# The last expert products in another order, and three final norms on GpSimd

**Trace summary.** One profiled execution on the slowest core, in us unless ns is written; L12 is line 12 of the kernel. 1 busy time (PEld: TensorE's weight loads), 2 busy tenths in 40 slices (PEclk: granted clock), 3 DMA queues, 4 the chain that ended last, 5 costly groups with the idle time before them and its releaser, 6 DMA issues.

```text
span 1231.0 us, 21274 instructions
## 1 busy us (share of the span) xinstructions
PE 1177.3 (96%) x6126; PEld 1007.2 (82%) x6126; DVE 926.7 (75%) x1214; ACT 848.3 (69%) x1042; POOL 253.0 (21%) x262
## 2 busy tenths in 40 slices
PE   5999999988999999999999999999999999999984
PEld 5999999977888888887788888888888888888872
DVE  5657887457777777758898867555888888888876
ACT  5538889567566666646777756555778777877775
POOL 2130000010111111012333213222322322322420
PEclk9999999999999999999999999999999999999997
DMA  7241110363233323346999987878999999999988
GB/s 289 89 127 40 43 44 29 83 183 95 87 114 93 107 91 91 120 173 246 389 393 404 382 271 254 322 250 315 393 380 384 395 378 377 390 373 373 401 304 334
DMA packets 67687, 295.60 MB, mean 240 GB/s; under 512 B 12469, under 2 KB 23094, under 8 KB 43058
## 3 DMA queue, kind: packets, MB, share of 16 engines
q1 hardware_dynamic: 48626, 252.63, 52.3%
q0 software_dynamic: 19008, 42.31, 14.1%
HBM read 263.98 MB, written 38.14 MB: 245 GB/s over the span
## 4 chain that ended last, share of the span: by engine, by line
PE 65%; DMA 20%; DVE 7%; ACT 4%; issue 3%; SPq 1%; POOL 0%; DVEq 0%; ACTq 0%; POOLq 0%
PE ps L2294 16%; PE ps L736 16%; DMA raw_w_gate<-in_w_gate 15%; PE ps L1360 8%; PE ps L2342 8%; PE ps L1312 4%; PE ps L758 2%; DVE g_lo L2499 2%; PE ps L1277 2%; ACT g_hi L2392 2%; PE ps L1288 2%; DMA raw_w_up<-in_w_up 2%; PE ps L1338 1%; PE ps L2281 1%; DMA z_a<-h_dram,ix_a 1%
## 5 line engine op out<-in xcount | busy, mean ns | idle before, releaser
L2499 DVE TENSOR_TENSOR g_lo<-raw_w_gate,g_hi 128x2048 fp32r<-128x2048 f32 x64 | 145.2, 2289 | 41.3 <-ACT g_hi L2392 41.1
L2499 DVE TENSOR_TENSOR d_lo<-raw_w_down,d_hi 128x2048 fp32r<-128x2048 f32 x62 | 140.5, 2289 | 44.5 <-ACT d_hi L2392 44.5
L2499 DVE TENSOR_TENSOR u_lo<-raw_w_up,u_hi 128x2048 fp32r<-128x2048 f32 x64 | 144.1, 2286 | 5.6 <-ACT u_hi L2392 5.2
L2392 ACT ACTIVATE g_hi<-raw_w_gate 128x2048 fp32r<-128x2048 f32 x64 | 120.9, 1913 | 37.6 <-DMA raw_w_gate<-in_w_gate 32.1
L2392 ACT ACTIVATE u_hi<-raw_w_up 128x2048 fp32r<-128x2048 f32 x64 | 120.9, 1913 | 17.3 <-DMA raw_w_up<-in_w_up 17.1
L736 PE MATMUL ps<-h_hi,w_hi 128*128 128x432 f32 (+2 forms) x368 | 127.6, 347 | 0.6 <-DVE w_lo L581 0.6
L736 PE MATMUL ps<-h_lo,w_hi 128*128 128x432 f32 (+2 forms) x368 | 126.3, 343 | 0.0
L736 PE MATMUL ps<-h_hi,w_lo 128*128 128x432 f32 (+2 forms) x368 | 126.1, 343 | 0.0
L2392 ACT ACTIVATE d_hi<-raw_w_down 128x2048 fp32r<-128x2048 f32 x62 | 116.8, 1909 | 13.5 <-DMA raw_w_down<-in_w_down 13.5
L2342 PE MATMUL ps<-d_hi,hid_hi 128*128 128x512 f32 x272 | 111.5, 410 | 0.7 <-DVE hid_lo L2528 0.7
L2342 PE MATMUL ps<-d_lo,hid_hi 128*128 128x512 f32 x272 | 107.3, 395 | 0.0
(11 more groups left out here) (374 smaller groups left out, 2729.9 us busy)
## 6 DMA issues: line engine op xcount, KB each, us to landing
raw_w_gate<-in_w_gate SPq DMA_DIRECT2D x64, 1024.0 KB, 10.8
raw_w_up<-in_w_up SPq DMA_DIRECT2D x64, 1024.0 KB, 12.5
raw_w_down<-in_w_down SPq DMA_DIRECT2D x62, 1024.0 KB, 12.0
k_win<-k_dram POOLq DMA_DIRECT2D x20, 384.0 KB, 5.7
w_raw<-in_w_in SPq DMA_DIRECT2D x14, 512.0 KB, 4.0
xh<-in_x SPq DMA_DIRECT2D x10, 512.0 KB, 3.4
h_dram<-xh SPq DMA_DIRECT2D x10, 512.0 KB, 3.8
u_dram<-u SPq DMA_DIRECT2D x10, 512.0 KB, 4.9
```

Source lines behind the costliest of these rows:

```text
L2392: act.activation(hi[c][:, :], raw[c][:, :], ACT.Copy).then_inc(hi_done, 1)
L2499: dve.tensor_tensor(lo[c][:, :], raw[c][:, :], hi[c][:, :].bitcast(F32), ALU.subtract).then_inc(lo_done, 1)
```

**Timings so far.**

| what | before |
|---|---|
| time, median of 3 runs | 1232.2 us (1231.37 to 1234.94) |
| profiled execution, span | 1231.0 us |
| PE busy | 1177.3 us (96%) |
| DVE busy | 926.7 us (75%) |
| ACT busy | 848.3 us (69%) |
| POOL busy | 253.0 us (21%) |
| chain that ended last | PE 65%, DMA 20%, DVE 7%, ACT 4% |

**Reference program.**

```python
def run_block(args):                   
    tok, e = args
    xb = u_pad[tok]
    hid = jax.nn.silu(xb @ w_g[e]) * (xb @ w_u[e])
    return hid @ w_d[e]
...
h = h + hier_moe(rmsnorm(h, p['ln_ffn_g']), p)
...
return rmsnorm(h, ln_final_g)[:, N_META:]
```

**Change tried.** TensorE runs up (last) before down (last but one), and puts the turn of the last hidden activations between the two halves of that down product; the two matmuls with `same` come between the halves of the last one. The last product has its own tensors for the split activations and its own PSUM banks. VectorE splits the last-but-one activations before it makes the index tiles, and makes the last hidden activations earlier; it norms tile 9 and `z_a` after the sums of `z_b`. GpSimd adds `y` to `z_a` and norms the tiles 2, 5 and 8, in two passes each. Two counting semaphores that nothing waits on become one that is there already.

```diff
@@ tensors
+    l_h_hi = over("last_hid_hi", [P, FT, P], at["g_ffn"], F32R)
+    l_h_lo = over("last_hid_lo", [P, FT, P], at["v_tok"], F32R)
+    ps_last = ps[:, 0:2, :]
+    BY_POOL = (2, 5, 8)
@@ sync: the stores of the ten tiles, in order
-            sp.wait_ge(normed, b + 1)
+            if b in BY_POOL:
+                sp.wait_ge(pool_normed, 2 * BY_POOL.index(b) + 2)
+            else:
+                sp.wait_ge(normed, BY_DVE.index(b) + 1)
             sp.dma_start(out[b * P:(b + 1) * P, :], z[b]).then_inc(stored, 16)
@@ gpsimd
+        def norm(b):
+            pool.wait_ge(rstd_done, b + 1)
+            pool.tensor_scalar(z[b], z[b], rstd[:, b:b + 1], None, ALU.mult).then_inc(pool_normed, 1)
+            pool.wait_ge(pool_normed, 2 * BY_POOL.index(b) + 1)
+            pool.tensor_tensor(z[b], z[b], g_final[:, :], ALU.mult).then_inc(pool_normed, 1)
+
+        pool.wait_ge(g_in, 16)
+        norm(BY_POOL[0])
+        pool.wait_ge(a_in, 16)
+        pool.wait_ge(y_out, most + 2)
+        pool.tensor_tensor(z_a, z_a, y[:, :], ALU.add).then_inc(a_summed, 1)
+        for b in BY_POOL[1:]:
+            norm(b)
+
         pool.wait_ge(same_done, 3)
         pool.wait_ge(stored, 16 * NB)
@@ tensor
+        def down_half(c, out, x_hi, x_lo, his, los):
+            for k in range(KDN):
+                for i in range(2):
+                    cols = slice(k * D + i * BANK, k * D + (i + 1) * BANK)
+                    for j, (h, w) in enumerate(((x_hi, his), (x_hi, los), (x_lo, his))):
+                        mm = pe.matmul(out[:, i, :], h[:, c * KDN + k, :], w[c][:, cols],
+                                       start=(c == 0 and k == 0 and j == 0), stop=(c == 1 and k == KDN - 1 and j == 2))
+            mm.then_inc(d_used, 1)
+
+        def down(m, between=None):
+            pe.wait_ge(h_lo_done, m + 2)
+            pe.wait_ge(y_out, m + 1)
+            for c in range(2):
+                pe.wait_ge(d_lo_done, 2 * m + 1 + c)
+                down_half(c, ps_y, h_hi, h_lo, d_hi, d_lo)
+                if c == 0 and between:
+                    between()
...
         gate(most + 1)
         turn_hid(most)
+        up(most + 1)
         pe.wait_ge(rows_done, 2)
         pe.transpose(ps_rows, rows_b[:, :], ident[:, :]).then_inc(rows_turned, 1)
-        down(most, d_lo_done, 2 * most + 1, d_hi, d_lo)
-        up(most + 1)
+        down(most, lambda: turn_hid(most + 1))
+        pe.wait_ge(h_lo_done, most + 3)
+        pe.wait_ge(l_lo_done, 1)
+        down_half(0, ps_last, l_h_hi, l_h_lo, g_hi, g_lo)
         pe.wait_ge(same_done, 1)
         pe.wait_ge(y_out, most + 2)
         pe.wait_ge(x_lo_done, most + 2)
         same_rows(0)
-        turn_hid(most + 1)
         same_rows(1)
-        down(most + 1, l_lo_done, 1, g_hi, g_lo)
+        pe.wait_ge(l_lo_done, 2)
+        down_half(1, ps_last, l_h_hi, l_h_lo, g_hi, g_lo)
@@ scalar
+        hid_split(most + 1, l_h_hi)
         act.wait_ge(x_turned, most + 2)
-        for b in range(2):
+        square_z(0)
+        y_from_psum(most, ix_a)
+        for b in range(1, NB):
             square_z(b)
-        y_from_psum(most, ix_a)
-        for b in range(2, 5):
-            square_z(b)
-        hid_split(most + 1)
-        for b in range(5, NB):
-            square_z(b)
-        act.wait_ge(summed, 1)
+        act.wait_ge(a_summed, 1)
         square_of(NB, z_a)
-        act.wait_ge(summed, 3)
+        act.wait_ge(summed, 2)
         square_of(NB + 1, z_b)
@@ vector
+        def root(b):
             dve.wait_ge(rms_done, b + 1)
             dve.reciprocal(rstd[:, b:b + 1], rms[:, b:b + 1]).then_inc(rstd_done, 1)
+
+        def norm(b, rows):
+            root(b)
             dve.wait_ge(rstd_done, b + 1)
...
+        hid_split(most)
         dve.wait_ge(tail_listed, 2)
         dve.tensor_copy(rows_b[:, :], ix_b[:, 0:1].to_broadcast([P, P])).then_inc(rows_done, 1)
         dve.tensor_copy(row_a[:, :], ix_a[:, 0:1]).then_inc(rows_done, 1)
-        hid_split(most)
         last_down(0)
+        hidden(most + 1)
+        last_down(1)
...
+        hid_split(most + 1, l_h_hi, l_h_lo)
...
-        last_down(1)
         dve.wait_ge(g_in, 16)
-        for b in range(2):
-            norm(b, z[b])
-        dve.wait_ge(a_in, 16)
-        dve.wait_ge(y_out, most + 2)
-        dve.tensor_tensor(z_a, z_a, y[:, :], ALU.add).then_inc(summed, 1)
-        norm(2, z[2])
-        hidden(most + 1)
-        norm(3, z[3])
-        hid_split(most + 1)
-        for b in range(4, NB):
-            norm(b, z[b])
-        norm(NB, z_a)
+        for b in range(NB - 1):
+            root(b) if b in BY_POOL else norm(b, z[b])
...
         dve.tensor_tensor(z_b, z_b, ps_same.rearrange("p b c -> p (b c)"), ALU.add).then_inc(summed, 1)
-        dve.wait_ge(summed, 2)
+        dve.wait_ge(summed, 1)
         dve.wait_ge(d_used, 2 * most + 4)
-        dve.scalar_tensor_tensor(out=z_b, in0=ps_y[:, :, :].rearrange("p b c -> p (b c)"), scalar=ix_b[:, 1:2].bitcast(F32),
+        dve.scalar_tensor_tensor(out=z_b, in0=ps_last.rearrange("p b c -> p (b c)"), scalar=ix_b[:, 1:2].bitcast(F32),
                                  in1=z_b, op0=ALU.mult, op1=ALU.add).then_inc(summed, 1)
+        norm(NB - 1, z[NB - 1])
+        norm(NB, z_a)
         norm(NB + 1, z_b)
```

More of the change, by code:

```diff
@@ L1916, in _ @@
         run(dve, step)
-    return raws, raw_in, dict(y_done=y_done, y_read=y_read, u_out=u_out, u_done=u_done, h2_out=h2_out, listed=listed, r_lo_done=r_lo_done,
+    return raws, raw_in, dict(waited=waited, y_done=y_done, y_read=y_read, u_out=u_out, u_done=u_done, h2_out=h2_out, listed=listed, r_lo_done=r_lo_done,
                               logits_done=logits_done, u_t_out=u_t_out, first_listed=first_listed, picked=(picked, NB + 1),
@@ L2061, in experts @@
     ps_same = ps[:, 2:4, :]
-    waited = sem("e_waited")
-    waited_sp = sem("e_waited_sp")
+    ps_last = ps[:, 0:2, :]
+    waited = waited_sp = mixed["waited"]
     g_arrived, u_arrived, d_arrived = (raw_in[w] for w in ("w_gate", "w_up", "w_down"))
@@ L2094, in experts @@
     normed = sem("c_normed")
+    pool_normed = sem("c_pool_normed")
+    a_summed = sem("c_a_summed")
     stored = sem("c_stored")
@@ L2112, in experts @@
     downs = (raw_d, d_hi, d_lo, d_arrived, d_hi_done, d_lo_done, d_used)
+    BY_POOL = (2, 5, 8)
+    BY_DVE = tuple(b for b in range(NB) if b not in BY_POOL)
     def field(eng, n, c, top):
@@ L2252, in _ @@
             pool.indirect_dma_start(rows, None, h2_dram, bass.IndirectOffsetOnAxis(ap=ix[:, 0:1], axis=0)).then_inc(done, 16)
+        def norm(b):
[10 more added lines that the diff above has]
+            norm(b)
         pool.wait_ge(same_done, 3)
         pool.wait_ge(stored, 16 * NB)
-        pool.wait_ge(normed, NB + 1)
+        pool.wait_ge(normed, len(BY_DVE) + 1)
         pool.sem_inc(waited, 1)
@@ L2259, in _ @@
                                 bounds_check=REAL - 1, oob_is_err=False).then_inc(a_stored, 16)
-        pool.wait_ge(normed, NB + 2)
+        pool.wait_ge(normed, len(BY_DVE) + 2)
         pool.sem_inc(waited, 1)
@@ L2330, in turn_hid @@
             mm.then_inc(hid_turned, 1)
-        def down(m, ready, need, his, los):
+        def down_half(c, out, x_hi, x_lo, his, los):
[7 more added lines that the diff above has]
+        def down(m, between=None):
             pe.wait_ge(h_lo_done, m + 2)
@@ L2355, in _ @@
         turn_x(2)
-        down(0, d_lo_done, 1, d_hi, d_lo)
+        down(0)
         pe.wait_ge(table_in, 16)
@@ L2363, in _ @@
             turn_x(i + 3)
-            down(i + 1, d_lo_done, 2 * i + 3, d_hi, d_lo)
+            down(i + 1)
         def same_rows(i):
@@ L2415, in silu_of, with hid_split @@
             act.activation(silu[:, :], ps_g[:, :], ACT.Silu).then_inc(silu_done, 1)
-        def hid_split(m):
+        def hid_split(m, h_hi=h_hi):
             act.wait_ge(hid_turned, m + 1)
@@ L2524, in hidden, with hid_split @@
             dve.tensor_tensor(hid[:, :], ps_u[:, :], silu[:, :], ALU.mult).then_inc(hid_done, 1)
-        def hid_split(m):
+        def hid_split(m, h_hi=h_hi, h_lo=h_lo):
             dve.wait_ge(h_hi_done, m + 1)
@@ L2570, in last_down @@
             dve.tensor_tensor(g_lo[c][:, :], raw_g[c][:, :], g_hi[c][:, :].bitcast(F32), ALU.subtract).then_inc(l_lo_done, 1)
-        def norm(b, rows):
+        def root(b):
             dve.wait_ge(rms_done, b + 1)
             dve.reciprocal(rstd[:, b:b + 1], rms[:, b:b + 1]).then_inc(rstd_done, 1)
+        def norm(b, rows):
+            root(b)
             dve.wait_ge(rstd_done, b + 1)
```

**Predicted.** Bound taken: DMA engines, then the last plain store. Tenth norm at about 1218.2 us instead of 1219.3, then about 5.4 us store and 6.2 us to the end, gave about 1.2 us less: 1230.9 us, range 1228.7 to 1233.2.

**Effect.** The edit cost 0.55% of the run time.

The time rose: 1239.75 us, the median of 7 runs (1236.23 to 1244.84), against 1232.2 us before. The ratio to the kernel before, estimated from all runs of both kernels and not from the two medians, is 1.0055, 95% interval 1.0033 to 1.0078, so about 6.8 us slower. The profiled execution has a span of 1236.5 us.

The account below looks back on a forecast made before the run.

Parts of the forecast that it names:

- TensorE ended its last product 10 us earlier: At the end of the experts: the last down product, which ended near 1217 us, was to end some 10 us earlier.
- The sum: At the tenth plain store: its norm, landing and the rest to the end give about 1.2 us less, perhaps 2.5.
- the tenth norm: On VectorE, behind the two `z_b` passes: it was to end at about 1218.2 us instead of 1219.3.
- the scatters of `z_a` and `z_b` wait for the last plain store: On GpSimd: both scatters wait for all ten plain stores, so `z_b` done about 5 us earlier is only slack.
- the way to the slower side: GpSimd's two passes per tile take 3 to 4 us each, tile 8 is 3 us late, time about 1235; slower 0.09.
- that the engines stay full: At the last plain stores: the DMA engines stay full, so the last store needs about 5.4 us as before.
- The 5.4 us of the last store: From the tenth norm to the landing of its store: about 5.4 us as before (median 5.5).

**Why the prediction was wrong.**

The main cause: GpSimd needs 21.3 us for the three tiles and the sum into `z_a`, and the ten plain stores leave in the order of the tiles. While the store of a tile that GpSimd had not done headed the queue (19.2 us of waits), the DMA engines, which in the kernel before were full to the last plain store, had nothing to move for 7.3 us; the end came 6.9 us later. (The end, and the times below, are counted from the issue of the first read of the ten tiles.) With GpSimd's part put on the old kernel alone, the ratio to before was 1.0072; with that part undone and the new order of the products kept, 1.0001. With two tiles on GpSimd and their stores moved behind those that were ready, it was 1.0002, though each pass took as long: then hardly any DMA time was lost. In the five kernels that have the new order and work on GpSimd, the DMA time lost and what the end came later than with all norms on VectorE agree within 0.6 us (7.3 and 7.7 us in the changed kernel).

- *Right: the kernel is bound by its DMA engines there, and the new order of the products is off that path.* TensorE ended its last product 10 us earlier, as foretold. With all norms back on VectorE and the new order kept, the end came 0.8 us earlier in the profile and not at all in the timed runs (ratio 0.9982 to 1.0019). The sum had said 1.2 us, but that this is near is luck: it was to come from the tenth norm, 1.1 us earlier, and that norm came 0.3 us later; the last store was 0.7 us shorter and the rest to the end 0.4.
- *Right: the scatters of `z_a` and `z_b` wait for the last plain store.* In the changed kernel `z_b` was normed 1.1 us earlier than before (31.9 against 33.0 us, where 5 us had been expected), and the scatter of `z_a` still started only at 39.7 us, behind the store.
- *Wrong, and the step that failed: the sum went by tile 9 on VectorE and gave GpSimd's passes no price.* They were put into the way to the slower side, at 3 to 4 us each and with a chance of 0.09. They took 2.35 to 3.82 us, so that sentence was near in the size of a pass; but it made only tile 8 late, by 3 us. Seven passes on one engine are a chain of 21.3 us. It began when tile 2's root was there, at 12.6 us, and ended at 34.1 us, where in the kernel before the last of the ten norms had ended at 26.0. To be done when the sum had tile 9 normed, at 24.8 us, the seven passes would have had to take under 1.8 us each. The only row of GpSimd at this size in the trace of before was a memset of 0.95 us, which reads nothing; no row gave a price.
- *Wrong as well: that the engines stay full.* The 5.4 us of the last store were taken over from a full queue. In the changed kernel the engines ran dry twice, and the last store landed in 3.8 us. With two tiles on GpSimd and the stores still in the order of the tiles, 4.8 us of DMA time were still lost and 4.2 us of the loss stayed (ratio 1.0032); with three tiles and their stores last, the ratio was 1.0046, since GpSimd's last pass ended at 33.0 us. Neither the number of tiles nor the order of the stores is the cause by itself. Nor is a late tenth norm: with two tiles and their stores moved it came 2.7 us later than before, and the end did not.
- *In no term of the sum: the passes lengthen each other.* The sum into `z_a` took 2.35 us with VectorE held still and 3.31 us beside it; VectorE's norm of 1.28 us took up to 3.40. This is some 3.4 of GpSimd's 21.3 us, and not the main cause: the stretched passes were there too in the run that lost nothing.

The Trainium skill, "GPSIMD Engine Reference", section 3.1 ("Elementwise — side-by-side cycle accounting"), gives 4497 ns for an add of two inputs of 2048 float32 elements on GpSimd against 2293 ns on VectorE, from which one would estimate about 2.25 us for 1024. The trace agrees: 2.35 us for 1024 elements per row with VectorE still. The Trainium skill, same page, section 4.1 ("Engine selection"), says that GpSimd runs an operation of one input at roughly line rate. Here the trace disagrees: with VectorE still, the multiplication with one scalar per row took 2.85 us, longer than the 2.35 us of the product of two tiles.

What stays open: how much of the loss falls to the length of the chain and how much to the order of the stores cannot be told as two terms, since each run took away only a part (3.0 us by the order alone, 2.6 us by the third tile alone, 6.8 us by both). Each of these is read from one profile, and the intervals of the first two ratios overlap with that of the changed kernel.

**What to carry to other kernels.**

Before work is moved to an engine that stands idle, price its whole list on it (here two passes for each tile at 5.2 us undisturbed, against 1.28 us on VectorE) and lay this chain beside the time when the last result is needed. Where transfers are the bound, ask what stands at the head of an in-order queue: a late item there takes away the time of all those ready behind it, so late items are issued behind the ready ones. That is enough only if the late chain ends in time: with three tiles it won 3.0 us of 6.9, with two tiles nearly all. And an engine that ends 10 us earlier gives nothing when the end hangs on a store that starts when the reads and norms are done.

**What the runs showed of the hardware.**

GpSimd and VectorE took turns. Two norms of VectorE in the changed kernel:

```profile
...
1205.75 1.28 DVE L2608 SCALAR_TENSOR_TENSOR raw_w_up<-raw_w_up,c_rstd,g_final 128x1024 f32<-128x1024 f32 x1
...
1207.50 3.40 DVE L2608 SCALAR_TENSOR_TENSOR raw_w_up<-raw_w_up,c_rstd,g_final 128x1024 f32<-128x1024 f32 x1
...
```

VectorE's norm that started at 1207.50 us beside GpSimd's product at 1207.48 took 3.40 us instead of 1.28: it ended at 1210.90, 1.07 us after GpSimd's pass, and GpSimd's next pass, started at 1209.79, then ended at 1213.10, 2.2 us after VectorE's. VectorE's passes over `z_b`, which read PSUM and one tile of SBUF, kept their 1.19 and 1.28 us beside GpSimd. The Trainium skill, "SBUF — State Buffer", section "Who interferes with whom", says that a VectorE instruction with two SBUF inputs contends with a GpSimd instruction that reads SBUF, that the pair of ports the two share is an exclusive lock, and that a VectorE instruction with at most one SBUF input does not contend (outside its two-port modes). These rows agree. But the norm that started at 1205.75 us kept its 1.28 us, though GpSimd's multiplication with the root, which reads a tile of SBUF, ran from 1204.54 to 1207.39 us and kept its 2.85. The same pair of rows, with the norm 1.2 us behind the start of the multiplication, stands in four other runs. So the two did not keep each other out for the whole of that instruction; why is open.

TensorE's granted clock in the changed kernel was 0.50, the lower of its two levels (1.2 GHz), from 1212 us on, after its last matmul ended at 1205.5 us; no matmul ran there.
